# Moving the high and low copies of the token sums by one step, and the closing normalization onto ScalarE, in a two-layer encoder kernel

## The chip, the cores and the metric

The kernel runs on one core of a Trainium2 chip. The metric is the device time of one execution in microseconds (us): 1786.98 us is the median of three runs (1783.23, 1786.98 and 1788.59). A core has a matrix engine (TensorE; PE in the profile, its weight loads PEld), VectorE (DVE), ScalarE (ACT), GpSimd (POOL) and SyncE (SP). Each takes its own instructions in the order in which they were written. They meet at semaphores: an instruction adds to one when it ends, and another engine waits for a count.

## The reference, cut to what matters

The input is 512 tokens of 1024 values, fp32. There are two layers. Each adds half of a gated feed-forward block, then an attention block, then half of a second feed-forward block to the residual stream; at the end the stream is normalized once more:

```
for layer in range(2):
    x = x + 0.5 * swiglu_ffn(rms_norm(x, g1), w_gate_up1, w_down1)    # inner width 2816
    x = x + mixer(rms_norm(x, gm))       # layer 0: sliding window; layer 1: latent attention
    x = x + 0.5 * swiglu_ffn(rms_norm(x, g2), w_gate_up2, w_down2)
return rms_norm(x, final_norm)           # x / sqrt(mean(x^2) + 1e-6) * gain, for each token
```

`swiglu_ffn(x)` is `(silu(x @ wg) * (x @ wu)) @ wd`.

## The kernel before, in words

**Splits.** TensorE multiplies fp32 values that are split into a high half and a low rest. ScalarE makes the high half by a copy into a narrower type, VectorE makes the rest by subtracting the copy from the source, and three matmuls (high by high, high by low, low by high) stand for one. So each operand costs a ScalarE instruction and then a VectorE instruction that waits for it.

**Units and periods.** Each of the four feed-forward blocks (f = 0 to 3) is cut into 30 units: units 0 to 9 are "gate" units (one 128-wide tile of gate and up columns), 10 to 13 "down" units, 14 to 21 gate, 22 to 25 down, 26 to 29 gate. A unit of two by two blocks is multiplied with seven products instead of eight (a Strassen scheme), numbered 1 to 7, each of 12 matmuls of 128x256. The work goes in periods: in period u, TensorE runs product 1 and 2 of unit u, 4 of unit u-1, 6 of u, 3 of u-1, 5 and 7 of u. Only in the two periods that open a run of down units (10 and 22, `opening`) do 3 of u-1 and 6 of u stand the other way round. Products (1, 2, 4, ...) of one unit accumulate in a few PSUM banks, and between them VectorE or ScalarE read the bank; a product waits for these readers.

**What ScalarE and VectorE do in a period.** Six weight fills (FA, FB, FU, FC, FD, FE; weights of the seven products) are split: high on ScalarE (`high_fill`, L947), low on VectorE (`low_fill`, L1323). GpSimd issues the DMAs that add weight blocks into the fill buffers. For a gate unit ScalarE copies three products out of PSUM (`s_1` L1089 after product 1, `u_2` L1107 after 6, `u_3` L1131 after 7: the third sum's copy), and VectorE adds the next product to them (L1607, L1547, and `finish`, L1575, which needs `u_3`). VectorE multiplies the gate by the norm (`normed_gate`, L1526), ScalarE takes its silu (L1073), VectorE multiplies on (L1532, L1538, L1567). For a down unit VectorE adds the product to the residual stream (`x_added`, L1513).

**Token sums.** The hidden rows (y) that the down units read need sums of their four blocks. In periods 3, 5, 7, 9 and 14, 17, 19, 21 (`COMBINED`), VectorE forms these sums (`mix`, L1333, L1337, L1341), and they are split like all else: `high_mixed` on ScalarE (L976, 128x1024) and `low_mixed` on VectorE (L1356). The products 4 to 7 of the down units 10 to 13 and 22 to 25 wait for the low halves.

The order at the end of such a period u, which the change touches, is this. ScalarE: silu of unit u-1, FD high, `high_mixed`, `u_3`; then in period u+1 FB high, FU high, a copy for the next fills, `s_1`. VectorE: `normed_gate` of u-1, FD low, `low_mixed`; then in period u+1 `finish` of u, FB low, FU low, L1607.

**The end.** The last block writes its result in token order: TensorE makes eight banks (four tiles of 128 tokens, two halves of 512 columns), c over six weight blocks for tiles 0 and 1 together, then tiles 2 and 3 one after the other. VectorE has meanwhile turned the residual stream into token order with sixteen transposes (`x_turned`, L1508): two each in periods 26 and 27, twelve after the last unit. Then, for each tile, VectorE adds the bank to the stream (L1918) and multiplies by the gain (L1920), for both halves; ScalarE squares and sums (L1285); VectorE adds the two sums (L1923), GpSimd takes the power -1/2 (L889), VectorE refines it (L1926, L1928) and scales both halves (L1930). SyncE sends a tile out once it is scaled; of the last tile ScalarE's queue sends the second half.

Of the kernel before, what the change touches and what calls it, by code (L numbers as in the profile page):

```python
# [9 lines left out]
ALU = mybir.AluOpType  # L10
# [60 lines left out]
P_FILL = {1: FA, 2: FA, 6: FB, 5: FU, 4: FC, 3: FD, 7: FE}  # L71


def first_fills(f):

    plain = [FU, FC, FA] if f % 2 else [FA, FU, FC]
    return [(k, 0) for k in plain] + [(k, 1) for k in ([FA, FU] if f == 0 else [FU, FA]) + [FB, FE]]
# [33 lines left out]
def opening(u):  # L111

    return UNITS[u][0] == "D" and UNITS[u - 1][0] == "G"


def product_order():
    out = [(q, 0) for q in (2, 5, 4)] + [(q, 1) for q in (1, 2, 5, 6, 7)]
    for u in range(2, NU):
        late = [(3, u - 1), (6, u)] if opening(u) else [(6, u), (3, u - 1)]
        out += [(1, u), (2, u), (4, u - 1)] + late + [(5, u), (7, u)]  # L120
    return out + [(4, NU - 1), (3, NU - 1)]


# [92 lines left out]
def combine_count(f, q, hidden):  # L216

    return 3 * PAIRED * f + (PAIRED if hidden else 0) + q + 1
# [146 lines left out]
def build(nc, x, gains, weights, a_sinks, consts, out):  # L365
# [3 lines left out]
    with ExitStack() as ctx:  # L369
# [3 lines left out]
        def sem(name):  # L373
            return ctx.enter_context(nc.semaphore(name))
# [93 lines left out]
        def x_final(t, half):  # L468

            return x_f[:, 2 * t + half, :]  # L470
# [109 lines left out]
        tok_mean = sem("tok_mean")  # L580
        tok_step = sem("tok_step")
        tok_out = sem("tok_out")

        block = ctx.enter_context(nc.Block())

# [307 lines left out]
        def _(act):  # L893
# [181 lines left out]
            def ffn(f):  # L1075
                end = SEG_AT[f + 1]
                begin(f)
                for u in range(1, NU):
# [44 lines left out]
                    high_fill(f, FD, u)  # L1123
                    if u == NU - 1:
                        high(SEG_AT[f] + 1, end)
                    if q is not None:
                        high_mixed(y_mix, combine_count(f, q, True), q % PAIRED)
                    if gate:
                        act.wait_ge(prod_done, product_count(f, 7, u))
                        act.wait_ge(e_5, at)  # L1130
                        a.activation(u_3, b[:, 0:HN], ACT.Copy).then_inc(e_7, 1)  # L1131
                for t in PLAIN[NU][:-1]:
                    hidden_high(f, t)
                high(SEG_AT[f] + 2, end)
# [144 lines left out]
            n = ffn(3)  # L1279
            for i in range(AHEAD, LAST):  # L1280
                high(n + i, len(BLOCKS))
            for i in range(TT):
                for half in range(2):
                    act.wait_ge(tok_x, 2 * i + half + 1)
                    a.activation(xg[:, half, :], x_final(i, half), ACT.Square, scale=D ** -0.5,  # L1285
                                 accum_out=sm[:, half, 0, i:i + 1]).then_inc(tok_sq, 1)
            act.wait_ge(tok_out, 2 * TT)
            act.dma_start(out[0, S - P:S, S:D], o_stage[:, (TT - 1) * D + S:TT * D]).then_inc(y_out, 16)

# [2 lines left out]
        def _(dve):  # L1292
# [217 lines left out]
            def x_added(c, half, src):  # L1510

                at = xT[:, c, half * HN:(half + 1) * HN]
                return v.scalar_tensor_tensor(at, src, -0.5 if c < PAIRED else 0.5, at, ALU.mult, ALU.add)  # L1513
# [70 lines left out]
            def ffn(f, m):  # L1584
                end = SEG_AT[f + 1]
                begin(f, m)
                for u in range(1, NU):
# [6 lines left out]
                    if opening(u):  # L1594
                        dve.wait_ge(prod_done, product_count(f, 1, u))
                        x_added(UNITS[u][2], 0, b).then_inc(e_1, 1)
                    low_fill(f, FU, u + 1)
                    if u > 1 and UNITS[u - 1][0] == "D":
                        finish_late(f, u - 1)
# [46 lines left out]
                    low_fill(f, FC, u)  # L1646
                    if q is not None:
                        mix(q % 2, k, 2)
                    if not gate:
                        dve.wait_ge(prod_done, product_count(f, 6, u))  # L1650
                        x_added(c0, 1, b).then_inc(e_6, 1)
# [12 lines left out]
                    low_fill(f, FD, u)  # L1664
                    if u == NU - 1:
                        low(SEG_AT[f] + 1, end)
                    if q is not None:
                        low_mixed(y_mix, k, q % PAIRED)
                    if f == FFNS - 1 and DOWN_END[1] < u < NU - 2:
                        i = u - DOWN_END[1] - 1  # L1670
# [227 lines left out]
            n = ffn(3, M_F)  # L1898
            for i in range(AHEAD, LAST):
                low(n + i, len(BLOCKS))  # L1900
            x_turned(range(2 * (NU - 3 - DOWN_END[1]), TT * TT))

            def tok_done(ins):

# [3 lines left out]

            dve.wait_ge(gain_in, 16)
            dve.wait_ge(xt_done, TT * TT)  # L1910
            for i in range(TT):
                one = slice(i, i + 1)
                o = [o_stage[:, (2 * i + half) * S:(2 * i + half + 1) * S] for half in range(2)]
                for half in range(2):
                    at = 2 * i + half
                    x_t = x_final(i, half)
                    dve.wait_ge(tok_full, at + 1)
                    v.scalar_tensor_tensor(x_t, TOK[at][:, :], -0.5, x_t, ALU.mult, ALU.add).then_inc(tok_x, 1)  # L1918
                    dve.wait_ge(tok_x, at + 1)
                    last = v.tensor_tensor(o[half], x_t, sq[:, half, :], ALU.mult)  # L1920
                tok_done(last)
                dve.wait_ge(tok_sq, 2 * i + 2)  # L1922
                v.tensor_scalar(st[:, 0, one], sm[:, 0, 0, one], sm[:, 1, 0, one], EPS, ALU.add, ALU.add  # L1923
                                ).then_inc(tok_mean, 1)
                dve.wait_ge(pow_done, count["stat"] + i + 1)
                tok_done(v.scalar_tensor_tensor(st[:, 2, one], st[:, 1, one], st[:, 1, one], st[:, 0, one],  # L1926
                                                ALU.mult, ALU.mult))
                tok_done(v.tensor_scalar(st[:, 4, one], st[:, 2, one], -0.5, 1.5, ALU.mult, ALU.add))  # L1928
                for half in range(2):
                    v.tensor_scalar(o[half], o[half], st[:, 4, one], st[:, 1, one], ALU.mult, ALU.mult  # L1930
                                    ).then_inc(tok_out, 1)


        @block.tensor
        def _(pe):
# [101 lines left out]
            def ffn(f, m, ready):  # L2037
                for c, up in PLAIN_START if f == 0 else PLAIN_ORDER:
                    if f > 0 and c == PAIRED - 1 and up:
                        sums(m, KD)  # L2040
                    plain_pair(f, c, up)
                if f > 0:
                    pe.wait_ge(evac_done, ready)
                product(f, 1, 1)
                product(f, 2, 1)
                if f > 0:
                    spread(m + 1)
                product(f, 5, 1)
                product(f, 6, 1)
                if f == 0:  # L2050
                    spread(m + 1)
                product(f, 7, 1)
                for u in range(2, NU):
                    product(f, 1, u)
                    product(f, 2, u)
                    product(f, 4, u - 1)
                    if opening(u):
                        product(f, 3, u - 1)
                        product(f, 6, u)
                    else:  # L2060
                        product(f, 6, u)
                        product(f, 3, u - 1)
                    product(f, 5, u)
                    product(f, 7, u)
                product(f, 4, NU - 1)
                product(f, 3, NU - 1)
                return SEG_AT[f]
# [352 lines left out]
```

## Time and profile before

| | us |
|---|---|
| median of three runs | 1786.98 |
| the profiled execution, its own time | 1787.7 |
| span in its profile | 1785.8 |
| TensorE (PE) busy | 1723.8 (97%) |
| TensorE weight loads (PEld) busy | 1612.4 (90%) |
| VectorE (DVE) busy | 1411.4 (79%) |
| ScalarE (ACT) busy | 1009.8 (57%) |
| GpSimd (POOL) busy | 434.9 (24%) |

The profiled execution is one execution; its time includes 1.9 us around the span. The granted clock of TensorE was 0.993 of full speed over the span. Busy time of TensorE counts matmuls that overlap in the pipeline, so 97% does not say that it ran at its peak. In the timeline the duration of an instruction reaches past the start of the next one on the same engine, so the step from start to start is shorter than the duration.

### The profile page before, as it was taken

Reading aid. Unit: us, or ns where it says so; the run is one execution under the profiler, and the core shown is the slowest. Engines: PE = TensorE matmul, PEld = TensorE weight load, DVE = VectorE, ACT = ScalarE, POOL = GpSimd, SP = SyncE. Lnnn points to the kernel's source line nnn. Section 1 sums busy time; section 2 is a strip of 40 time slices with the busy share of each in tenths; the row PEclk is TensorE's granted clock in tenths of the full one; section 3 lists DMA queues with packets and bytes.
Section 4 is the critical chain, followed back from the end, with each engine's and each line's share of the span. In section 5 each row is a group of like instructions: output and inputs, shape, how many; then the busy total and the mean of one; then the engine's idle time right before and its main releaser. Section 6 shows DMA issues by size and latency. Waiting matters only on the chain. (4 is left out here: it accounts for less than half of the span.)

```text
span 1785.8 us, 35301 instructions
## 1 busy us (share of the span) xinstructions
PE 1723.8 (97%) x12929; PEld 1612.4 (90%) x12929; DVE 1411.4 (79%) x2769; ACT 1009.8 (57%) x2008; POOL 434.9 (24%) x495
## 2 busy tenths in 40 slices
PE   8999999999999999999999999999999999999996
PEld 7999999977899999998999999987867889999995
DVE  6887887667778878867788788767897778878788
ACT  6564665446665655555665565543565556565552
POOL 2333333011023333330233333200000043333310
PEclk8999999999999999999999999999999999999998
DMA  6999899443449998994699989834112389998961
GB/s 189 203 202 212 193 200 237 100 116 90 135 104 201 199 218 196 202 220 128 132 205 201 212 200 203 195 100 120 28 41 60 124 182 200 208 214 194 209 160 48
DMA packets 170377, 293.80 MB, mean 165 GB/s; under 512 B 22689, under 2 KB 56670, under 8 KB 170206
## 3 DMA queue, kind: packets, MB, share of 16 engines
q0 software_dynamic: 66816, 121.66, 39.8%
q1 hardware_dynamic: 101824, 168.13, 31.0%
q8 instruction: 105, 1.72, 0.4%
q10 hardware_dynamic: 1566, 1.74, 0.3%
q14 instruction: 66, 0.54, 0.1%
HBM read 163.29 MB, written 2.10 MB: 93 GB/s over the span
## 5 line engine op out<-in xcount | busy, mean ns | idle before, releaser
L2004 PE MATMUL bank<-h_all,w_all 128*128 128x256 f32 x2352 | 671.9, 286 | 23.7 <-ACT work L1131 11.3
L2005 PE MATMUL bank<-h_all,w_all 128*128 128x256 f32 x2352 | 665.9, 283 | 0.0
L2006 PE MATMUL bank<-h_all,w_all 128*128 128x256 f32 x2352 | 665.8, 283 | 0.0
L829 POOL DMA_DIRECT2D work<-r_all x348 | 306.6, 1021 | 964.1 <-DVE w_all L1323 589.6
L2004 PEld LDWEIGHTS bank<-h_all,w_all 128*128 128x128 f32 x2352 | 451.3, 192 | 35.1 <-DVE w_all L1323 20.1
L2005 PEld LDWEIGHTS bank<-h_all,w_all 128*128 128x128 f32 x2352 | 451.6, 192 | 0.0
L2006 PEld LDWEIGHTS bank<-h_all,w_all 128*128 128x128 f32 x2352 | 451.6, 192 | 0.0
L1323 DVE TENSOR_TENSOR w_all<-work,w_all 128x512 fp32r<-128x512 f32 x352 | 234.0, 687 | 106.7 <-ACT w_all L947 106.1
L1323 DVE TENSOR_TENSOR w_all<-r_all,w_all 128x512 fp32r<-128x512 f32 (+1 forms) x356 | 300.0, 864 | 2.5 <-ACT w_all L947 0.4
L947 ACT ACTIVATE w_all<-r_all 128x512 fp32r<-128x512 f32 (+1 forms) x356 | 266.5, 768 | 58.2 <-PE bank L2006 56.8
L947 ACT ACTIVATE w_all<-work 128x512 fp32r<-128x512 f32 x352 | 209.4, 622 | 101.9 <-PE bank L2006 55.3
L2004 PE MATMUL bank<-y_all,w_all 128*128 128x256 f32 x896 | 254.1, 284 | 12.0 <-DVE w_all L1323 12.0
L2005 PE MATMUL bank<-y_all,w_all 128*128 128x256 f32 x896 | 253.5, 283 | 0.0
L2006 PE MATMUL bank<-y_all,w_all 128*128 128x256 f32 x896 | 253.5, 283 | 0.0
L1073 ACT ACTIVATE work<-work 128x256 f32<-128x256 f32 x168 | 69.9, 416 | 301.0 <-DVE work L1526 301.0
L2004 PEld LDWEIGHTS bank<-y_all,w_all 128*128 128x128 f32 x896 | 171.9, 192 | 13.4 <-DVE w_all L1323 13.4
L2005 PEld LDWEIGHTS bank<-y_all,w_all 128*128 128x128 f32 x896 | 172.0, 192 | 0.0
L2006 PEld LDWEIGHTS bank<-y_all,w_all 128*128 128x128 f32 x896 | 172.0, 192 | 0.0
L1513 DVE SCALAR_TENSOR_TENSOR xT<-bank,xT 128x256 f32<-128x256 f32 x224 | 92.0, 420 | 58.7 <-PE bank L2006 57.7
L838 POOL DMA_DIRECT2D r_all<-r_all x116 | 103.5, 893 | 129.8 <-issue 129.8
L1955 PE MATMUL bank<-y_all,w_all 128*128 128x512 f32 x272 | 106.9, 393 | 0.0
L1957 PE MATMUL bank<-y_all,w_all 128*128 128x512 f32 x272 | 106.0, 390 | 0.0
(226 smaller groups left out, 2673.3 us busy)
## 6 DMA issues: line engine op xcount, KB each, us to landing
work<-r_all POOLq DMA_DIRECT2D x348, 256.0 KB, 4.7
r_all<-ffn_gu SPq DMA_DIRECT2D x88, 512.0 KB, 5.0
r_all<-r_all POOLq DMA_DIRECT2D x116, 256.0 KB, 6.5
r_all<-ffn_gu SPq DMA_DIRECT2D x88, 256.0 KB, 6.0
work<-ffn_gu SPq DMA_DIRECT2D x88, 256.0 KB, 5.1
r_all<-ffn_d SPq DMA_DIRECT2D x32, 512.0 KB, 5.0
x_f<-ffn_e SPq DMA_DIRECT2D x24, 384.0 KB, 5.3
work<-ffn_d SPq DMA_DIRECT2D x32, 256.0 KB, 4.3
```

Of the source, the lines that this page charges most:

```text
L829: pool.dma_start(chain[g % CHAIN], plain[(u + 2) % 3][:, part * S:(part + 1) * S], accum_op=ALU.add).then_inc(chain_sum[g % CHAIN], 16)
L838: pool.dma_start(single[u % SINGLE], plain[(u + 2) % 3][:, 0:S], accum_op=ALU.add).then_inc(single_sum[u % SINGLE], 16)
L947: a.activation(hi, src, ACT.Copy).then_inc(fill_hi, 1)
L1073: a.activation(buf, buf, ACT.Silu).then_inc(silu_done, 1)
L1323: v.tensor_tensor(lo, src, hi.bitcast(F32), ALU.subtract).then_inc(fill_lo, 1)
L1513: return v.scalar_tensor_tensor(at, src, -0.5 if c < PAIRED else 0.5, at, ALU.mult, ALU.add)
L1955: t.matmul(b[:, :], wh, hi[:, c, :], start=c == 0, stop=False)
L1957: last = t.matmul(b[:, :], wl, hi[:, c, :], start=False, stop=c == k - 1)
L2004: t.matmul(o, wh, xh, start=c == 0 and not on, stop=False, skip_group_check=on)
L2005: t.matmul(o, wh, xl, start=False, stop=False, skip_group_check=on)
L2006: last = t.matmul(o, wl, xh, start=False, stop=c == PAIRED - 1, skip_group_check=on)
```

## The change

It does three things. First, in all eight periods with token sums ScalarE copies `u_3` first and makes `high_mixed` after it, and VectorE makes `low_mixed` one period later: after `finish` and FB low (and, in an opening period, after the first `x_added`), ahead of FU low. Second, the opening periods get the common order of products: 6 of u ahead of 3 of u-1. Third, the end: VectorE no longer scales the output. It forms the last factor in one more small instruction, and ScalarE scales both halves by it, behind the squares of the next tile; the gain products of VectorE no longer follow each sum at once, and one of the twelve late transposes moves into period 28.

```diff
+def mixed_late(u):
+    return u in COMBINED
...
-        late = [(3, u - 1), (6, u)] if opening(u) else [(6, u), (3, u - 1)]
-        out += [(1, u), (2, u), (4, u - 1)] + late + [(5, u), (7, u)]
+        out += [(1, u), (2, u), (4, u - 1), (6, u), (3, u - 1), (5, u), (7, u)]
...
# ScalarE, period u
-                    if q is not None:
+                    if q is not None and not mixed_late(u):
                         high_mixed(y_mix, combine_count(f, q, True), q % PAIRED)
                     if gate:
                         act.wait_ge(prod_done, product_count(f, 7, u))
                         act.wait_ge(e_5, at)
                         a.activation(u_3, b[:, 0:HN], ACT.Copy).then_inc(e_7, 1)
+                    if mixed_late(u):
+                        high_mixed(y_mix, combine_count(f, q, True), q % PAIRED)
...
# ScalarE, the end
+            def scaled_out(i):
+                act.wait_ge(tok_rms, i + 1)
+                act.wait_ge(tok_o, 2 * i + 2)
+                for half in range(2):
+                    o = o_stage[:, (2 * i + half) * S:(2 * i + half + 1) * S]
+                    a.activation(o, o, ACT.Copy, scale=st[:, 5, i:i + 1]).then_inc(tok_out, 1)
             for i in range(TT):
                 for half in range(2):
                     act.wait_ge(tok_x, 2 * i + half + 1)
                     a.activation(xg[:, half, :], x_final(i, half), ACT.Square, scale=D ** -0.5,
                                  accum_out=sm[:, half, 0, i:i + 1]).then_inc(tok_sq, 1)
+                if i > 0:
+                    scaled_out(i - 1)
+            scaled_out(TT - 1)
...
# VectorE, period u
                     if opening(u):
                         dve.wait_ge(prod_done, product_count(f, 1, u))
                         x_added(UNITS[u][2], 0, b).then_inc(e_1, 1)
+                    if mixed_late(u - 1):
+                        q = COMBINED[u - 1]
+                        low_mixed(y_mix, combine_count(f, q, True), q % PAIRED)
                     low_fill(f, FU, u + 1)
...
+                    if f == FFNS - 1 and u == NU - 2:
+                        x_turned(range(4, 5))
...
-                    if q is not None:
+                    if q is not None and not mixed_late(u):
                         low_mixed(y_mix, k, q % PAIRED)
...
# VectorE, the end
-            x_turned(range(2 * (NU - 3 - DOWN_END[1]), TT * TT))
+            x_turned(range(5, TT * TT))
...
+                v.tensor_scalar(st[:, 5, one], st[:, 4, one], st[:, 1, one], None, ALU.mult).then_inc(tok_rms, 1)
...
+            for i in range(TT):
+                token_sum(i, 0)     # L1918 before
+                token_sum(i, 1)
+                token_gain(i, 0)    # L1920
+                token_mean(i)       # L1923, waits for both sums of squares
+                token_gain(i, 1)
+                token_factor(i)     # L1926, L1928 (wait for the power), then the new factor
```

## Rows read from the trace of the kernel before

**Rows 1.** Waits of TensorE, 545 to 632, then 689 to 756 us: total, times, longest.
```profile
PE bank L2004 <- DVE w_all L1323: 2.0, 4, 1.5
PE bank L2004 <- ACT work L1131: 1.2, 3, 0.9
...
PE bank L2004 <- DVE w_all L1323: 1.8, 3, 1.5
PE bank L2004 <- ACT work L1131: 0.5, 2, 0.4
```

**Rows 2.** All waits of VectorE, 545 to 632; then the longest, 1717 to 1747 us.
```profile
DVE w_all L1323 <- ACT w_all L947: 8.0, 8, 1.0
DVE y_all L1356 <- ACT y_all L976: 1.0, 4, 0.3
...
DVE w_all L1323 <- ACT w_all L947: 2.0, 2, 1.0
```

**Rows 3.** Waits of the whole run: VectorE's for the high token sums.
```profile
DVE y_all L1356 <- ACT y_all L976: 7.2, 28, 0.3
```

**Rows 4.** Timeline, VectorE, periods 5 and 6, 7, and 10 (f=1): start, duration, instruction.
```profile
572.20 0.69 DVE L1323 TENSOR_TENSOR w_all<-work,w_all 128x512 fp32r<-128x512 f32 x1 [1.00 <-ACT w_all L947]
573.16 1.23 DVE L1356 TENSOR_TENSOR y_all<-work,y_all 128x1024 fp32r<-128x1024 f32 x1 [0.27 <-ACT y_all L976]
574.30 0.42 DVE L1575 TENSOR_TENSOR work<-bank,work 128x256 f32<-128x256 f32 x1
574.63 1.28 DVE L1323 TENSOR_TENSOR w_all<-work,w_all 128x512 fp32r<-128x512 f32 x2
575.84 0.42 DVE L1607 TENSOR_TENSOR work<-bank,work 128x256 f32<-128x256 f32 x1
...
593.17 0.69 DVE L1323 TENSOR_TENSOR w_all<-work,w_all 128x512 fp32r<-128x512 f32 x1 [1.00 <-ACT w_all L947]
...
622.42 0.42 DVE L1513 SCALAR_TENSOR_TENSOR xT<-bank,xT 128x256 f32<-128x256 f32 x1
```

**Rows 5.** Timeline, ScalarE, the same end of period 5.
```profile
572.07 1.05 ACT L976 ACTIVATE y_all<-work 128x1024 fp32r<-128x1024 f32 x1
573.02 0.36 ACT L1131 ACTIVATE work<-bank 128x256 f32<-128x256 f32 x1
573.28 1.15 ACT L947 ACTIVATE w_all<-work 128x512 fp32r<-128x512 f32 x2
```

**Rows 6.** Timeline, TensorE: product 7 of unit 10 (f=1), and the last matmul.
```profile
622.94 0.35 PE L2004 MATMUL bank<-y_all,w_all 128*128 128x256 f32 x1 [1.49 <-DVE w_all L1323]
...
1770.54 0.39 PE L2363 MATMUL bank<-h_all,y_all 128*128 128x512 f32 x1
```

**Rows 7.** Timeline, VectorE, the end: transposes, first tile, last tile.
```profile
1747.34 15.18 DVE L1508 STREAM_TRANSPOSE x_f<-xT 32x1024 f32<-32x1024 f32 x12
1762.61 0.69 DVE L1918 SCALAR_TENSOR_TENSOR x_f<-bank,x_f 128x512 f32<-128x512 f32 x1
...
1765.50 0.21 DVE L1923 TENSOR_SCALAR st<-sm 128x1 f32<-128x1 f32 x1
1766.40 0.22 DVE L1926 SCALAR_TENSOR_TENSOR st<-st 128x1 f32<-128x1 f32 x1 [0.69 <-POOL st L889]
...
1766.85 1.00 DVE L1930 TENSOR_SCALAR r_all<-r_all,st 128x512 f32<-128x512 f32 x2
...
1777.98 0.68 DVE L1918 SCALAR_TENSOR_TENSOR x_f<-bank,x_f 128x512 f32<-128x512 f32 x1
...
1782.16 1.00 DVE L1930 TENSOR_SCALAR r_all<-r_all,st 128x512 f32<-128x512 f32 x2
```

**Rows 8.** Timeline, ScalarE, the second square of the first tile.
```profile
1764.67 0.63 ACT L1285 ACTIVATE xg<-x_f 128x512 f32<-128x512 f32 x1 [0.60 <-DVE x_f L1918]
1765.20 0.19 ACT L1285 ACTIVATION_READ_ACCUMULATOR xg<-x_f 128x1 f32 x1
```

**Rows 9.** Instructions grouped by line and form: ScalarE's scaled copy of 128x512 (busy, mean ns).
```profile
L988 ACT ACTIVATE work<-xT,gT 128x512 f32<-128x512 f32 x24 | 17.1, 714 | 9.1 <-DVE xT L1434 9.1
```

More of the change, by code:

```diff
@@ L582, in build @@
         tok_out = sem("tok_out")
+        tok_o = sem("tok_o")
+        tok_rms = sem("tok_rms")
         block = ctx.enter_context(nc.Block())
@@ L1910, in _, with token_sum, token_gain, token_mean @@
             dve.wait_ge(xt_done, TT * TT)
-            for i in range(TT):
-                one = slice(i, i + 1)
[L1913 to L1921, printed above, removed]
+            def token_sum(i, half):
+                at = 2 * i + half
+                x_t = x_final(i, half)
+                dve.wait_ge(tok_full, at + 1)
+                v.scalar_tensor_tensor(x_t, TOK[at][:, :], -0.5, x_t, ALU.mult, ALU.add).then_inc(tok_x, 1)
+            def token_gain(i, half):
+                at = 2 * i + half
+                dve.wait_ge(tok_x, at + 1)
+                v.tensor_tensor(o_stage[:, at * S:(at + 1) * S], x_final(i, half), sq[:, half, :], ALU.mult
+                                ).then_inc(tok_o, 1)
+            def token_mean(i):
+                one = slice(i, i + 1)
                 dve.wait_ge(tok_sq, 2 * i + 2)
@@ L1924, in _, with token_factor @@
                                 ).then_inc(tok_mean, 1)
+            def token_factor(i):
+                one = slice(i, i + 1)
                 dve.wait_ge(pow_done, count["stat"] + i + 1)
@@ L1928, in _ @@
                 tok_done(v.tensor_scalar(st[:, 4, one], st[:, 2, one], -0.5, 1.5, ALU.mult, ALU.add))
-                for half in range(2):
-                    v.tensor_scalar(o[half], o[half], st[:, 4, one], st[:, 1, one], ALU.mult, ALU.mult
-                                    ).then_inc(tok_out, 1)
+                v.tensor_scalar(st[:, 5, one], st[:, 4, one], st[:, 1, one], None, ALU.mult).then_inc(tok_rms, 1)
[6 more added lines that the diff above has]
+                token_factor(i)
         @block.tensor
@@ L2056, in ffn @@
                     product(f, 4, u - 1)
[L2057 to L2062, printed above, removed]
+                    product(f, 6, u)
+                    product(f, 3, u - 1)
                     product(f, 5, u)
```

## The prediction

> **What bounds the kernel now.** I read the table of busy times first, then the waits of TensorE and of VectorE in two stretches of one feed-forward block, then the timeline of the engines around the moved instructions, and last the timeline of the end.
>
> TensorE is busy for 97% of the span, so its gaps look like all there is to win. Inside the two stretches that hold seven of the eight periods with token sums, it waits 2.0 + 1.2 and 1.8 + 0.5 us [rows 1]: for `u_3` (L1131), which `high_mixed` holds up, and for VectorE's low halves (L1323), of which the product 7 of the opening period is the largest, 1.49 us [rows 6]. The reader should not stop at the waiting engine but ask what its releaser was doing. From 545 to 632 us, periods 3 to 10, VectorE waits for ScalarE alone: eight times 1.0 us for FD high (L947) and four times 0.25 us for `high_mixed` [rows 2]. No wait for TensorE is among them. So VectorE goes round on its own, one instruction behind the other, and the time of such a stretch is the length of VectorE's chain; TensorE is the one that follows. FD low of period 5 starts at 572.20 and that of period 7 at 593.17 [rows 4]: a pair of periods takes 20.97 us because VectorE's chain is that long. The last wait of VectorE, that of L1513 at 622.42 to 622.84, releases product 7 of unit 10 at 622.94 [rows 4, 6], so the whole delay of the chain reaches TensorE there.
>
> The end is a chain too: VectorE's transposes, then four tiles, 5.12 us each (1762.61 to 1777.98 are three [rows 7]), while TensorE was done at 1770.9 [rows 6].
>
> **First part: `u_3` first, `low_mixed` a step later.** No instruction is added or removed in these periods; what changes is where VectorE waits. I go along period 5 [rows 4, 5].
>
> Before: FD low starts at 572.20. VectorE's steps from start to start are 0.605 us for a fill of 512 columns (574.63 to 575.84 holds two), 0.33 for `finish` (574.30 to 574.63) and 1.14 for `low_mixed` (573.16 to 574.30). So VectorE is free at 572.81, waits 0.35 us until `high_mixed` ends at 573.12, does `low_mixed`, `finish` and two fills, and is at L1607 at 575.84.
>
> After: ScalarE starts `u_3` at 572.07 in place of `high_mixed`; the two together take as long as before, so FB high still starts at 573.28 and ends some 0.62 us later, at 573.90 (mean of the two in the pair of 1.15 us, which overlap by about 0.1). VectorE is free at 572.81, does `finish` (`u_3` is there from 572.43) and is free at 573.14. Now comes FB low, which needs FB high: it starts at 573.93, after 0.79 us without work. In the old order `low_mixed` filled this very time. Then FB low to 574.53, `low_mixed` to 575.67, FU low to 576.28: L1607 starts 0.43 us later than before. The wait of 0.79 us has taken the place of the one of 0.35.
>
> What is queued behind that wait is all of VectorE's period: L1607, the norms, the next fills, and through them ScalarE's silu and FD high of the next period. What the order of ScalarE gains (`u_3` 0.95 us earlier, FB low 0.7 us earlier) goes to TensorE, which then waits less at product 4 and more at a later one; as VectorE never waits for it there, nothing comes back.
>
> The chain is as tight wherever `low_mixed` waits for `high_mixed`: 28 times in the run [rows 3], seven a block (all but period 14, where both are on time and VectorE's slack takes the delay). 28 times 0.43 is **12.0 us** more. Bounds: not below 0 if slack that I do not see covers the new wait, up to 28 x 0.79 = 22 if the old wait stayed as well; the steps above leave no room for either, so I take 9.8 (28 x 0.35) to 14 as its own range. GpSimd's DMA issues for later fills hang on FB low and FU low; one comes earlier, the other 0.43 us later, which is the same delay counted once.
>
> **Second part: product 6 ahead of 3 in opening periods.** Product 6 of unit 10 needs all low token sums, and these now come a period later: after FD low, `finish`, the wait, FB low, the first `x_added` (0.33) and `low_mixed` (1.23), 3.9 us behind the start of FD low. TensorE reaches product 6 earlier and stands there. I cost that at nothing: product 7 has to wait for L1513 in any case, and L1513, at 622.85 then, lies 8.7 us behind FD low of period 9 (572.20 + two pairs of 20.97 = 614.14), so product 6 has 4.8 us to be done in. If that cover were gone, it would be some 1.5 us, TensorE's present wait in an opening [rows 6], in each of eight.
>
> **Third part: the end.** From the first sum of a tile: the second sum starts 0.61 later; the two squares on ScalarE follow the first sum's landing at 0.73 and take 0.72 each (1764.67 to 1765.39 [rows 8]), done at 2.17; the mean is 0.11 behind (1765.50), at 2.28; the refinement 0.90 behind that (1765.50 to 1766.40, GpSimd's power in it), at 3.18; two small steps of 0.45 together (1766.40 to 1766.85) lead to the new factor at 3.63 [rows 7]. With 0.12 for that small instruction (half of such a step, an estimate) the next tile starts at 3.75. The four gain products and sums lie beside the squares and the power. 5.12 - 3.75 = 1.37, three times: 4.1 us less. ScalarE's scaling lies beside the next tile for three tiles; in the last it is on the path. Two copies of 0.71 us [rows 9], the second 0.62 behind, end 1.33 us after 3.82, at 5.15. Before, the last scaling ended 5.18 us after its tile's start (1783.16 - 1777.98): no gain. The output of the third tile now leaves some 3.4 us into the last one and can hold up the last transfers by 0 to 0.3 us; I take 0.1.
>
> For multiplications the Trainium skill ("ScalarE: Activation LUTs", Rules for kernel authors) says to use VectorE and not ScalarE. The trace agrees on the single instruction (0.71 against 0.50 us [rows 7, 9]); by the rule alone, with ScalarE's pair on the path of all four tiles, the end would gain 1.3 us less.
>
> The moved transpose takes 15.18 / 12 = 1.27 us from the end. It goes into period 28, but from 1717 to 1747 us VectorE's longest waits are again the two of 1.0 us for ScalarE's FD high [rows 2], so it lengthens a chain that has no slack by what it takes away later: 0, with 1.27 at most to be gained. The end in sum: **-4.0 us**, from -3.0 to -5.5. TensorE's last product, some 1770.9 + 1.2, is still ahead of the last tile's sums at 1773.8.
>
> **The sum.** +12.0 - 4.0 = +8.0 us. The profiled execution took 1787.7 us (1785.8 of span and 1.9 around it), 0.7 above the median of the runs. On the median: 1786.98 + 8.0 = 1795.0 us. Its own range is 1791 to 1799.
>
> **The rivals.** About 0.3%, 5.4 us, is what a measurement of this kernel can tell from no change.
>
> A, faster: TensorE's waits count, not VectorE's chain. Then the waits for `u_3` go, 1.2 + 0.5 us a block [rows 1], four times 1.7 = 6.8, and the end gains 4.0: 1776.2 us. For it: TensorE is 97% busy and names `u_3` as what it waits for. Against it: VectorE has no wait for TensorE over a whole stretch [rows 2], so a TensorE that waits less at one product waits more at the next. It decides from the point where VectorE has 0.43 us a pair to spare. The Trainium skill ("Perfetto Trace Analysis", Optimization Strategy) advises this way: look for the gaps of the most contended engine, and make what it waits for start sooner. No run here shows yet which of the two holds.
>
> B, no change: the new wait is covered (FB high ready sooner, or FB low's earlier landing pulling the next DMAs and fills forward), and only the end counts: 1783.0 us, -0.2%. For it: FB low does land 0.7 us earlier. Against it: FB high stands behind `high_mixed` on ScalarE, whatever came before.
>
> C, slower still: product 6's wait for the low token sums is not covered, 1.49 us [rows 6] in each of eight openings, 12 us on top: 1807 us. Against it: the 4.8 us above.
>
> **How the numbers follow.** The forecast 0.66, A 0.09, B 0.15, C 0.10. The range 1782.5 to 1799 takes in B and leaves out A, C and a little of the forecast, some 0.2. Slower by over 0.3% (above 1792.3): C and most of the forecast, 0.67. Within 0.3%: most of B and the forecast's low edge, 0.21. Faster: A and a part of B, 0.12.
>
> **What would show it.** In the profile after, the wait of VectorE at L1356's counterpart should be gone and FB low should wait 0.7 to 0.8 us for ScalarE's FB high after each of 28 `finish`; FD low of periods 5 and 7 should lie 21.4 us apart; TensorE should wait at product 6 of units 10 and 22 for `low_mixed`; the four tiles should lie 3.75 us apart, and the transposes after the last unit should end as far from the last product as now. If the pair of periods stays at 20.97 us or gets shorter, the first part is wrong, and the forecast with it.

## The result, and the profile after

The changed kernel took 1797.15 us (median of six runs, 1794.47 to 1800.08), the kernel before 1785.01 us in the runs beside it. The ratio is 1.0068, with a 95% interval of 1.0056 to 1.0081: slower by 12.1 us. The forecast was slower by 8.0.

The page of the kernel after begins so:

```profile
span 1794.7 us, 35306 instructions
## 1 busy us (share of the span) xinstructions
PE 1720.3 (96%) x12929; PEld 1612.3 (90%) x12929; DVE 1407.7 (78%) x2765; ACT 1010.1 (56%) x2016; POOL 436.0 (24%) x495
```

Busy times tell nothing of 12 us. The waits do. These are VectorE's and TensorE's waits of the kernel after in the first run of token sums of block f=1 (545 to 634 us), the answer to [rows 1, 2] (total, times, longest):

```profile
DVE w_all L1342 <- ACT w_all L953: 10.9, 12, 1.0
...
PE bank L2044 <- ACT work L1095: 3.0, 3, 1.0
PE bank L2044 <- DVE w_all L1342: 2.5, 2, 1.8
```

VectorE had eight waits of 1.0 us for FD high and four of 0.25 us for the high token sums. It now has twelve, all for ScalarE's high halves: the four for the sums are gone and four longer ones have come. TensorE no longer waits for `u_3`; it waits more, and at other places: 5.5 us in this stretch where it was 3.2. (In the kernel after, L1342 is `low_fill`, L1594 `finish`, L1375 `low_mixed`, L1532 `x_added` and L1629 the old L1607 on VectorE; on ScalarE L953 is `high_fill`, L982 `high_mixed` and L1095 `s_1`.)

VectorE's timeline of the kernel after, end of period 5 and start of period 6, and FD low of period 7 (start, duration, instruction), beside [rows 4]:

```profile
573.37 0.69 DVE L1342 TENSOR_TENSOR w_all<-work,w_all 128x512 fp32r<-128x512 f32 x1 [1.00 <-ACT w_all L953]
573.98 0.42 DVE L1594 TENSOR_TENSOR work<-bank,work 128x256 f32<-128x256 f32 x1
575.11 0.69 DVE L1342 TENSOR_TENSOR w_all<-work,w_all 128x512 fp32r<-128x512 f32 x1 [0.71 <-ACT w_all L953]
575.71 1.22 DVE L1375 TENSOR_TENSOR y_all<-work,y_all 128x1024 fp32r<-128x1024 f32 x1
576.85 0.69 DVE L1342 TENSOR_TENSOR w_all<-work,w_all 128x512 fp32r<-128x512 f32 x1
577.45 0.42 DVE L1629 TENSOR_TENSOR work<-bank,work 128x256 f32<-128x256 f32 x1
...
594.80 0.69 DVE L1342 TENSOR_TENSOR w_all<-work,w_all 128x512 fp32r<-128x512 f32 x1 [1.00 <-ACT w_all L953]
```

FD low, `finish`, then 0.71 us of waiting ahead of FB low, and only then `low_mixed`, which used to fill that time. This wait stands 28 times in the run, always behind `finish`. From FD low to L1629 it is 4.08 us; the old L1607 came 3.64 us behind FD low [rows 4]. From FD low of period 5 to that of period 7 it is 21.43 us; it was 20.97.

TensorE's timeline of the kernel after, products 6 and 7 of unit 10 in the same block, and product 7 of unit 22, beside [rows 6]:

```profile
619.08 0.36 PE L2044 MATMUL bank<-y_all,w_all 128*128 128x256 f32 x1 [0.66 <-DVE w_all L1342]
...
625.48 0.36 PE L2044 MATMUL bank<-y_all,w_all 128*128 128x256 f32 x1 [1.82 <-DVE w_all L1342]
...
751.22 0.35 PE L2044 MATMUL bank<-y_all,w_all 128*128 128x256 f32 x1 [1.81 <-DVE w_all L1342]
```

The wait at product 7 of an opening was 1.49 us and is 1.8, with another one of 0.66 ahead of it. The rows name the fill's line (L1342); what product 7 waits for last is `x_added` (L1532), which ends at 625.38, 0.10 us ahead of it. What follows that longer wait shows in windows of 6 us from product 7 on. The columns are busy times and instructions of TensorE, its weight loads, VectorE, ScalarE and GpSimd, then the granted TensorE clock, the DMA share and GB/s; first the four windows after units 22 (f=1), 10 and 22 (f=2) and 10 (f=3) of the kernel after:

```profile
751.20:757.20 6.00, 5.98 (x37) 6.00 (x38) 4.51 (x10) 3.02 (x6) 1.77 (x2) 0.72 0.91 236
980.10:986.10 6.00, 5.99 (x37) 6.00 (x38) 4.47 (x10) 3.02 (x6) 1.77 (x2) 0.72 0.90 231
1107.30:1113.30 6.00, 5.96 (x50) 5.99 (x51) 4.86 (x12) 4.08 (x7) 1.75 (x2) 1.00 0.90 237
1546.80:1552.80 6.00, 5.99 (x37) 6.00 (x38) 4.42 (x10) 3.02 (x6) 1.75 (x3) 0.72 0.88 230
```

and one such window of the kernel before:

```profile
973.90:979.90 6.00, 6.00 (x50) 6.00 (x51) 4.86 (x12) 4.08 (x7) 1.77 (x2) 1.00 1.01 247
```

In three of the eight openings the granted clock fell behind product 7: 37 matmuls in the time of 50, although TensorE is "busy" all the time. Inside such a window the clock is at its lower level:

```profile
752.00:755.00 3.00, 3.00 (x16) 3.00 (x15) 1.92 (x4) 2.98 (x6) 0.00 (x0) 0.50 0.99 270
```

A granted clock of 0.50 is 1.2 in place of 2.4 GHz. From product 1 of the opening unit to that two units later it is 24.7 us in these three openings and 23.2 in the other five: 1.5 us each, 4.5 in all. None of the eight windows of the kernel before has less than 1.00.

The end of the kernel after, VectorE's timeline of one tile, beside [rows 7]:

```profile
1777.14 0.21 DVE L1953 TENSOR_SCALAR st<-sm 128x1 f32<-128x1 f32 x1 [0.21 <-ACT xg L1301]
1777.27 0.68 DVE L1946 TENSOR_TENSOR r_all<-x_f,sq 128x512 f32<-128x512 f32 x1
1778.43 0.22 DVE L1960 SCALAR_TENSOR_TENSOR st<-st 128x1 f32<-128x1 f32 x1 [0.47 <-POOL st L895]
...
1779.00 1.28 DVE L1940 SCALAR_TENSOR_TENSOR x_f<-bank,x_f 128x512 f32<-128x512 f32 x2
...
1782.92 1.28 DVE L1940 SCALAR_TENSOR_TENSOR x_f<-bank,x_f 128x512 f32<-128x512 f32 x2
```

and GpSimd's in the same stretch:

```profile
1777.44 0.95 POOL L895 TENSOR_TENSOR st<-st,mhalf 128x1 f32<-128x1 f32 x1 [35.63 <-DVE st L1953]
1781.38 0.93 POOL L895 TENSOR_TENSOR st<-st,mhalf 128x1 f32<-128x1 f32 x1 [2.99 <-DVE st L1953]
```

Tiles lie 3.92 us apart (1779.00 to 1782.92); they lay 5.12. From the mean to the refinement's first step it is 1.29 us and was 0.90 [rows 7]: GpSimd's power takes 0.93 to 0.95 us while VectorE's gain product (L1946, 1777.27) runs beside it. It had taken 0.54 to 0.57.

### The profile page after: what moved, and what is told of

It reads as the page before. It is cut to its first block and busy times, and to the rows that moved or that the text cites. A ratio compares the mean times of both kernels' runs of the same rounds, so it can differ in the third digit from the quotient of the medians.

```text
span 1794.7 us, 35306 instructions
## 1 busy us (share of the span) xinstructions
PE 1720.3 (96%) x12929; PEld 1612.3 (90%) x12929; DVE 1407.7 (78%) x2765; ACT 1010.1 (56%) x2016; POOL 436.0 (24%) x495
## 5 line engine op out<-in xcount | busy, mean ns | idle before, releaser
L1342 DVE TENSOR_TENSOR w_all<-work,w_all 128x512 fp32r<-128x512 f32 x352 | 236.3, 688 | 127.2 <-ACT w_all L953 126.8
L953 ACT ACTIVATE w_all<-r_all 128x512 fp32r<-128x512 f32 (+1 forms) x356 | 266.2, 769 | 66.6 <-PE bank L2046 65.5
L1342 DVE TENSOR_TENSOR w_all<-r_all,w_all 128x512 fp32r<-128x512 f32 (+1 forms) x356 | 300.4, 864 | 2.9 <-ACT w_all L953 0.4
L2044 PE MATMUL bank<-y_all,w_all 128*128 128x256 f32 x896 | 258.4, 288 | 19.8 <-DVE w_all L1342 19.8
L953 ACT ACTIVATE w_all<-work 128x512 fp32r<-128x512 f32 x352 | 208.2, 621 | 92.6 <-PE bank L2046 57.1
L2045 PE MATMUL bank<-y_all,w_all 128*128 128x256 f32 x896 | 256.1, 286 | 0.0
L2046 PE MATMUL bank<-y_all,w_all 128*128 128x256 f32 x896 | 256.0, 286 | 0.0
L2044 PEld LDWEIGHTS bank<-y_all,w_all 128*128 128x128 f32 x896 | 174.1, 194 | 22.9 <-DVE w_all L1342 22.6
L2046 PEld LDWEIGHTS bank<-y_all,w_all 128*128 128x128 f32 x896 | 174.4, 195 | 0.0
L2045 PEld LDWEIGHTS bank<-y_all,w_all 128*128 128x128 f32 x896 | 174.3, 195 | 0.0
L1532 DVE SCALAR_TENSOR_TENSOR xT<-bank,xT 128x256 f32<-128x256 f32 x224 | 92.3, 420 | 61.8 <-PE bank L2046 61.0
```

The costliest lines, as they stand in the source:

```text
L953: a.activation(hi, src, ACT.Copy).then_inc(fill_hi, 1)
L1342: v.tensor_tensor(lo, src, hi.bitcast(F32), ALU.subtract).then_inc(fill_lo, 1)
L2044: t.matmul(o, wh, xh, start=c == 0 and not on, stop=False, skip_group_check=on)
L2045: t.matmul(o, wh, xl, start=False, stop=False, skip_group_check=on)
L2046: last = t.matmul(o, wl, xh, start=False, stop=c == PAIRED - 1, skip_group_check=on)
```

## The experiments

All runs were timed beside the kernel before on the same chip. The table gives the time from the start of a unit's product 1 to that of a later unit's, in block f=1, read from TensorE's timeline; 10.08 us a unit is the time of its products with no wait.

```
units      before  e1     after  e2     e4     e5     e6     e10
6 to 8     20.98   20.96  21.42  21.42  20.90  20.74  20.62  20.16
8 to 9     10.88   10.89  11.34  11.34  10.83  10.67  10.54  10.08
10 to 11   12.17   12.17  13.14  13.58  12.09  11.63  11.52  11.53
11 to 12   10.08   10.08  10.08  11.10  10.09  10.08  10.08  10.08
20 to 21   10.90   10.88  11.33  11.33  10.82  10.66  10.55  10.09
22 to 23   12.40   12.35  13.94  14.31  12.08  11.65  11.52  11.52
23 to 24   10.08   10.09  10.76  10.38  10.08  10.08  10.08  10.07
```

**The third part alone: e1_end.** Against the changed kernel, the edit puts the token sums and the product order back as they were:

```diff
-def mixed_late(u):
-    return u in COMBINED
...
+        late = [(3, u - 1), (6, u)] if opening(u) else [(6, u), (3, u - 1)]
```

Expected:

> The third part alone: the four tiles of the end with ScalarE's scaling and the transpose moved into period 28; the token sums and the product order are those of before. Chain theory (VectorE's own round sets the time; the end is a chain of its own): a pair of periods stays at 20.97 us, tiles lie 3.9 us apart as in the changed kernel, period 28 is 1.4 us longer, the stretch behind the last unit 4.8 us shorter, in all -3.4 us against before, about 1781.6 us. The granted TensorE clock stays at 1.00 in every opening. Rival (the end hangs on something else, such as the last outputs): 0, about 1785. If the changed kernel's dips of the granted clock came from the end or from the program's size, they would show here too.

Measured: 1781.21 us beside 1784.72, ratio 0.9982 (0.9973 to 0.9992), -3.5 us. Pairs stay at 20.96, product 7's wait at 1.49 us, the granted clock behind it at 1.00 in all eight openings, and the tiles lie 3.92 us apart on average. So the end gives 3.5 us and has no part in the loss or in the clock.

**The first part alone: e2_sums.** Only the places of `u_3`, `high_mixed` and `low_mixed` change; openings keep their order and the end is the old one.

```diff
+                    if mixed_late(u - 1):
+                        q = COMBINED[u - 1]
+                        low_mixed(y_mix, combine_count(f, q, True), q % PAIRED)
                     low_fill(f, FU, u + 1)
...
-                    if q is not None:
+                    if q is not None and not mixed_late(u):
                         low_mixed(y_mix, k, q % PAIRED)
```

> The first part alone: u_3 ahead of high_mixed and low_mixed one step later; openings keep product 3 ahead of 6 and the end is that of before. Chain theory: every pair of periods takes 21.42 us in place of 20.97, FB low waits 0.8 us for FB high, 28 times 0.43 = +12 us (+10 to +14), about 1796 us, with the granted clock at 1.00 in the openings if its dips come from the new product order, and up to some 4 us more if they come from the first part. Rival A (TensorE's waits count): -7 us, about 1778. Rival D (most of the loss of the changed kernel is the granted clock in its openings, not VectorE's round): pairs of periods near 20.97 and a total within 4 us of before.

Measured: 1805.89 us, ratio 1.0119 (1.0098 to 1.0139): +21.2 us, above all that was expected. The pairs are 21.42 us, as by the chain, with the same twelve waits of VectorE. Rival A is off by 28 us. What lies above the 12 is in the openings. TensorE's wait at product 7 of unit 10 in block f=3, the same to 0.01 us in all eight openings:

```profile
1554.87 0.55 PE L2014 MATMUL bank<-y_all,w_all 128*128 128x256 f32 x1 [2.73 <-DVE w_all L1330]
```

and windows of 6 us behind three of them (f=3 unit 10, f=2 unit 22, f=1 unit 22) in the same run:

```profile
1554.90:1560.90 6.00, 6.00 (x28) 6.00 (x29) 3.81 (x9) 3.02 (x6) 1.62 (x3) 0.50 0.85 225
1114.80:1120.80 6.00, 5.97 (x50) 6.00 (x51) 4.86 (x12) 4.08 (x7) 2.14 (x3) 1.00 0.94 240
758.80:764.80 6.00, 6.00 (x38) 6.00 (x39) 4.38 (x10) 3.02 (x6) 1.62 (x2) 0.72 0.85 226
```

Behind six of the eight the granted clock is below 1.00. By the same two units as above they cost 1.4 to 1.5 us each and once 2.7, 10.0 us in all. That is 12 + 10 in the profiled execution, the slowest of the six (1810.72 us), beside the 21.2 between the medians. So the second part, the new order, takes a part of this back: in the changed kernel the wait of 2.73 us is split into 0.66 and 1.8 with products 6, 3 and 5 between, and three openings fall in place of six. The medians say the same: 21.2 - 3.5 = 17.7 us for the first and third parts alone, 12.1 with the second. That the split is the reason is argued; no run has the split alone.

**The second part alone: e3_order.**

```diff
-        late = [(3, u - 1), (6, u)] if opening(u) else [(6, u), (3, u - 1)]
-        out += [(1, u), (2, u), (4, u - 1)] + late + [(5, u), (7, u)]
+        out += [(1, u), (2, u), (4, u - 1), (6, u), (3, u - 1), (5, u), (7, u)]
```

> The second part alone: product 6 ahead of 3 in opening periods, all else as before. Chain theory: TensorE reaches product 7 at the same moment and waits 1.65 us there as before, product 6 finds the low token sums ready; periods 10 and 22 stay at 12.2 us, 1785 us (0 +- 1), granted clock 1.00. Rival G (the order has a price or a gain of its own): periods 10 and 22 differ from 12.2 us by over 0.3.

Measured: 1786.17 us beside 1783.67, ratio 1.0012 (1.0002 to 1.0022). Unit 10 to 11 takes 12.17 to 12.19 us in all four blocks and unit 22 to 23 takes 12.17 to 12.21 in three, so the order itself moves nothing there. In the fourth (f=2) unit 22 to 23 takes 12.67, over the 0.3 of rival G, but with a wait of 0.55 us at product 4, ahead of what the order touches; the kernel before takes 12.41 there, with 0.40 at the same place. One detail of the expectation fell: the wait at product 7 is 0.72 us, with another of 0.55 at product 6, not one of 1.5 whole. The 0.12% (2.5 us between the medians) is in no stretch that the order touches; it is below what I call a difference, and I leave it open.

**The wait alone: e8_long_wait.** The kernel before, with no part of the change:

```diff
                 dve.wait_ge(fill_hi, fill_count(f, kind, u))
+                if kind == FE and opening(u):
+                    step_done(v.tensor_tensor(lo, src, hi.bitcast(F32), ALU.subtract))
```

> The kernel before with nothing of the change; only in the eight opening periods VectorE does the low half FE twice, the same result, so that its sum that releases product 7 comes 0.9 to 1.0 us later and TensorE waits about 2.6 us there in place of 1.65. If the length of that wait alone brings the fall of the granted clock: half clock behind product 7 in 4 to 6 of the 8 openings, some 1.3 us each, in all 8 x 0.95 + 5 x 1.3 = +14 us, 1799. Rival I (the fall needs something else of the first part, such as ScalarE's order or the later sums): granted clock 1.00 behind every product 7 and +7.6 us, 1792.5.

Measured: 1800.30 us, ratio 1.0092 (1.0078 to 1.0106), +16.6 us. TensorE's wait at product 7 is 2.22 us in every opening (f=3 here), and the windows behind it (f=3 and f=2, unit 10) again differ:

```profile
1548.25 0.41 PE L2006 MATMUL bank<-y_all,w_all 128*128 128x256 f32 x1 [2.22 <-DVE w_all L1325]
...
1548.20:1554.20 6.00, 5.95 (x37) 5.98 (x38) 4.44 (x10) 3.02 (x6) 1.70 (x2) 0.72 0.87 224
982.20:988.20 6.00, 5.99 (x50) 6.00 (x51) 4.86 (x12) 4.09 (x7) 1.96 (x3) 1.00 0.94 243
```

Five of the eight openings have the fall, 1.5 us each; the longer wait itself costs 0.72 us eight times, which makes 13.2 of the 16.6; the two profiled executions differ by 13.5, so the rest is not in the openings. Rival I is out: a longer wait at this place is enough, without anything of the first part.

**`low_mixed` back ahead of FB low: e4_low_ahead.** The changed kernel with one move on VectorE:

```diff
                         finish(f, u - 1)
+                        if mixed_late(u - 1):
+                            q = COMBINED[u - 1]
+                            low_mixed(y_mix, combine_count(f, q, True), q % PAIRED)
                         low_fill(f, FB, u)
...
-                    if mixed_late(u - 1):
-                        q = COMBINED[u - 1]
-                        low_mixed(y_mix, combine_count(f, q, True), q % PAIRED)
                     low_fill(f, FU, u + 1)
```

> The changed kernel with one move: low_mixed goes ahead of FB low, behind finish, so that it again fills VectorE's time until FB high is there; u_3 stays first on ScalarE. Chain theory: the wait of FB low for FB high goes, VectorE waits some 0.15 us for high_mixed instead, L1607's counterpart starts 0.08 us earlier than before the change (28 times: -2 us) and the pair of periods returns to 20.8 to 21.0 us; with -3.4 us of the end about 1780 us (1778 to 1783), less whatever the granted clock costs in openings (up to +4). Rival D (the granted clock in the openings): with the same waits at product 7 of the openings the loss stays, about 1793. Rival E (FB low 0.7 us earlier was worth something to TensorE, and it is given back here): no better than the changed kernel, 1797.

Measured: 1780.29 us beside 1784.72, ratio 0.9980 (0.9971 to 0.9990). This one move is worth some 16 us against the changed kernel, 12 of the wait and 4.5 of the clock. VectorE's waits of this run, 545 to 626 us:

```profile
DVE w_all L1342 <- ACT w_all L953: 8.0, 8, 1.0
DVE y_all L1375 <- ACT y_all L982: 0.8, 4, 0.2
```

The four waits for FB high are gone and four of 0.2 us for `high_mixed` are back; pairs are 20.90, 0.08 shorter than before, as worked out; no opening has a fall. FB low is as late as before the change and it costs nothing: rival E is out. Rival D had fallen with e2, whose pairs are 21.42 us with no fall in them; e4 alone could not have told, since TensorE's wait at product 7 went down too, to 0.72 us. The new wait of FB low was most of the loss.

**Both copies one step further: e5_high_behind.**

```diff
                         high_fill(f, FB, u)
                         high_fill(f, FU, u + 1)
+                        if mixed_late(u - 1):
+                            q = COMBINED[u - 1]
+                            high_mixed(y_mix, combine_count(f, q, True), q % PAIRED)
                         single_copy(f, u + 2)
...
-                    if mixed_late(u):
-                        high_mixed(y_mix, combine_count(f, q, True), q % PAIRED)
...
+                    low_fill(f, FU, u + 1)
                     if mixed_late(u - 1):
                         q = COMBINED[u - 1]
                         low_mixed(y_mix, combine_count(f, q, True), q % PAIRED)
-                    low_fill(f, FU, u + 1)
```

> The changed kernel with both copies one step further back: high_mixed behind the FB and FU high halves of the next period, low_mixed behind FU low. FB low then finds FB high ready. Chain theory: the 0.8 us wait of FB low goes and nothing takes its place, VectorE's period with token sums is 0.35 us shorter than before by the wait removed, less about 0.1 for ScalarE's later s_1: 28 times -0.24 = -6.7 us, and -3.4 of the end, about 1775 us; pairs of periods near 20.7 us. Rival F (ScalarE is late next: high_mixed now stands ahead of s_1, silu and FD high, and VectorE waits longer at those): the gain is lost there, pairs at 20.97 or more, 1781 us or more. Rival E: no better than the changed kernel.

Measured: 1772.94 us, ratio 0.9942 (0.9929 to 0.9954), -11.8 us. VectorE's timeline of this run, periods 5 and 6:

```profile
566.95 0.69 DVE L1343 TENSOR_TENSOR w_all<-work,w_all 128x512 fp32r<-128x512 f32 x1 [1.00 <-ACT w_all L953]
567.56 0.42 DVE L1595 TENSOR_TENSOR work<-bank,work 128x256 f32<-128x256 f32 x1
567.90 1.28 DVE L1343 TENSOR_TENSOR w_all<-work,w_all 128x512 fp32r<-128x512 f32 x2
569.21 1.23 DVE L1376 TENSOR_TENSOR y_all<-work,y_all 128x1024 fp32r<-128x1024 f32 x1
570.35 0.42 DVE L1630 TENSOR_TENSOR work<-bank,work 128x256 f32<-128x256 f32 x1
```

From FD low to L1630 it is 3.40 us with no wait but the one ahead of FD low: 0.24 less than before, and the pair is 0.24 shorter (20.74). So the idea of the change pays once both copies stand where their waits are covered.

**`low_mixed` into the wait ahead of FD low: e6_low_in_wait.** Against e5:

```diff
-                    if mixed_late(u - 1):
+                    if mixed_late(u - 1) and opening(u):
...
+                    if mixed_late(u - 1) and not opening(u):
+                        low_mixed(y_mix, combine_count(f, COMBINED[u - 1], True), COMBINED[u - 1] % PAIRED)
                     low_fill(f, FD, u)
```

> The kernel with both copies behind (the run e5_high_behind), and in gate periods low_mixed goes further, to just ahead of FD low, where VectorE waits 1.00 us for ScalarE's FD high in each period; in opening periods it stays behind FU low. Chain theory: low_mixed's 1.14 us fill that wait and put FD low 0.1 to 0.2 us later, so a period with sums is about 1 us shorter on VectorE and TensorE sets the time: pairs of periods go from 20.75 to 20.2 to 20.3 us, single ones from 10.67 to 10.1, some 2 us a block, -6 to -8 us against that run, 1765 to 1767 us. Rival H (the later FD low and low_mixed's traffic cost what is won, or something else holds the period at 20.75): 1771 to 1774.

Measured: 1772.42 us beside 1783.67, ratio 0.9931 (0.9919 to 0.9944): hardly better than e5, so the expectation missed and rival H's range came. Pairs went from 20.74 to 20.62 only. VectorE's timeline of this run at the start of period 6 shows a new wait:

```profile
566.85 1.28 DVE L1343 TENSOR_TENSOR w_all<-work,w_all 128x512 fp32r<-128x512 f32 x2
569.01 0.42 DVE L1630 TENSOR_TENSOR work<-bank,work 128x256 f32<-128x256 f32 x1 [0.88 <-PE bank L2049]
```

and ScalarE's what stands ahead of it:

```profile
567.09 1.05 ACT L982 ACTIVATE y_all<-work 128x1024 fp32r<-128x1024 f32 x1
568.04 0.61 ACT L970 ACTIVATE r_all<-work 128x512 f32<-128x512 f32 x1
568.56 0.36 ACT L1098 ACTIVATE work<-bank 128x256 f32<-128x256 f32 x1
```

The row puts VectorE's wait down to TensorE, but the product that L1630 needs (2 of unit 6) ended at 567.39; L1630 also adds `s_1` (L1098), which ends at 568.92, behind `high_mixed` (L982). In the same block L1630 waits 0.88 us at 548.38, at 569.01 and at 589.63, once behind each sum: the chain ends on the next engine.

**`high_mixed` behind `u_2`, and both gain products first: e10_high_last.** Against e6, on ScalarE; the end is changed as in e7 below:

```diff
-                        if mixed_late(u - 1):
+                        if mixed_late(u - 1) and opening(u):
...
                         a.activation(u_2[u % 2], b[:, 0:HN], ACT.Copy).then_inc(e_6, 1)
+                    if mixed_late(u - 1) and not opening(u):
+                        high_mixed(y_mix, combine_count(f, COMBINED[u - 1], True), COMBINED[u - 1] % PAIRED)
```

> The run e6_low_in_wait with two more edits: in gate periods high_mixed goes from ahead of s_1 to behind u_2, where ScalarE has 2.8 us without work, and at the end both gain products stand ahead of the mean, as in e7_gains_first. If what held that run at 20.62 us a pair is ScalarE's high_mixed ahead of s_1 (VectorE waited 0.9 us for the sum behind s_1): that wait goes, pairs of periods 20.16 to 20.25 us, single ones 10.1 in place of 10.54, some 1.3 us a block and 5 in all, and the granted clock at 1.00 in the openings: 1766 to 1768 us. Rival (TensorE's own wait at product 6 of period 6 has another cause): pairs stay at 20.6, 1772.

Measured: 1760.28 us beside 1786.09, ratio 0.9864 (0.9845 to 0.9883), -25.8 us. TensorE's waits of this run, 538 to 620 us:

```profile
PE bank L2049 <- DVE w_all L1345: 1.2, 1, 1.2
PE bank L2049 <- ACT work L1098: 0.2, 1, 0.2
```

Pairs are 20.16 and single units 10.08: TensorE's own time. The gain over e6 is twice the 5 us expected: the steps add up to 2.4 to 2.8 us a block, since the units from 4 to 6 (0.6 to 0.9 us) and from 18 to 20 (0.47) were held by the same wait, and I had left them out. This version beats both kernels.

**What GpSimd's power costs: e7_gains_first.** The run e5 with two lines in another order:

```diff
-                token_mean(i)
                 token_gain(i, 1)
+                token_mean(i)
```

> The run e5_high_behind with both gain products of a tile ahead of its mean, so that VectorE does nothing beside GpSimd's power. If the gain product beside it is why GpSimd's power takes 0.93 us: 0.55 us again, mean to factor 0.90 us in place of 1.26, the mean itself 0.3 us later, and the tiles 3.85 to 3.9 us apart (3.92 before). Rival: the power takes 0.9 us whatever runs beside it, and the tiles lie 4.2 us apart. The whole time is that of e5_high_behind within 1.5 us.

A single execution took 1774.44 us, 1.5 above the median of e5. GpSimd's and VectorE's timelines of one tile of this run:

```profile
1759.82 0.55 POOL L895 TENSOR_TENSOR st<-st,mhalf 128x1 f32<-128x1 f32 x1 [3.29 <-DVE st L1954]
...
1759.53 0.21 DVE L1954 TENSOR_SCALAR st<-sm 128x1 f32<-128x1 f32 x1
1760.41 0.22 DVE L1961 SCALAR_TENSOR_TENSOR st<-st 128x1 f32<-128x1 f32 x1 [0.67 <-POOL st L895]
```

The power is back at 0.55 us and the refinement 0.88 us behind the mean. The mean comes later, so the tiles lie 3.84 us apart, a gain of 0.08 each: a cause shown, and little won.

## Why the prediction was right or wrong

**VectorE's chain: right, and to size.** The new wait ahead of FB low, worked out as 0.79 us without work, is 0.80 (575.11 less 573.98 and 0.33 for `finish`; the timeline, which counts `finish` to its last write, has 0.71) and stands 28 times. L1629 is 0.44 us later where 0.43 was forecast. (Rows 4 show no wait ahead of the L1513 at 622.42 that the prediction calls VectorE's last wait; it is the end of the chain, as the prediction uses it.) TensorE's timeline gives back the sum: the steps of the table above and that from 18 to 20, taken over the four blocks without the falls of the clock, are 3.0 to 3.2 us a block, 12.3 in all, against the 12.0 forecast. It does not give it back wait by wait: 18 to 20 takes 20.63 us where it took 20.66, and the openings (10 to 11, 22 to 23) are 0.7 to 1.0 us longer where one sum would be 0.43. From unit 12 to 24, which hold three of the sums, the growth is 1.13 to 1.36 us a block, against 3 x 0.43 = 1.29. e4 takes away that wait alone and the 12 us with it.

**TensorE's waits: the place half right.** They did go to a later product and come to nothing as gain. But at product 6 of the gate units that follow a sum it is `s_1` that they end on, 0.9 to 1.1 us after most sums and 0.25 in period 18, which I had not named, and at product 6 of an opening it is FB low (0.66 us); `low_mixed` holds up only the last three matmuls of that product, by 0.04 us.

**The opening: the step that failed.** "I cost that at nothing: product 7 has to wait for L1513 in any case" held for VectorE's time and for the cover of product 6 (rival C's 12 us did not come). It left out what a longer standstill does to TensorE itself. By the table of waits and falls below, the 1.49 us of before is on one side and the 1.8 of after on the other. What the runs showed in its place is the granted clock: this term, put at nothing, was 3 x 1.5 = 4.5 us in the profiled execution.

**The end: right in kind, 0.5 us too good.** The tile period came out at 3.92 in place of 3.75, because I took the refinement's 0.90 us from rows in which VectorE stood idle beside GpSimd, and put a gain product there: 1.26 to 1.29 us in place of 0.90, offset in part by the mean, which came at 2.09 in place of 2.28. -3.5 us in e1 for -4.0. The scaling on ScalarE, 1.3 us for its two copies, did lie beside the next tile, so the price from the rule on multiplications was not paid. (The prediction gives that price as 1.3 us; a pair of 1.33 us on the path of three more tiles would have been 4.0.) The moved transpose was worth nothing, as forecast: 1.4 us more in period 28 and 1.3 less behind it. One sign missed here: the transposes end 9.3 us ahead of the start of TensorE's last matmul and not 8.0 as before, as that matmul now comes 1.4 us later after unit 29.

**The sum.** 12.3 + 4.5 - 3.5 = +13.3 us, against +12.1 between the medians. Between the two profiled executions it is only +8.9: the other 4.4 lie ahead of unit 6 of a block (3.9) and in unit 28 of block f=0 (0.6), in stretches that vary without the change: unit 1 to 2 of block f=0 takes 13.74 us before, 13.88 in e1, 14.94 in e2, 12.54 in e4; unit 4 to 6 of block f=2 takes 21.77 before and 20.66 in e1, which has the old sums. That the single execution comes near the forecast of +8.0 is chance: the forecast lacked 4.5, and this execution lacks as much for another reason.

**The rivals.** B fell with the 28 waits that stand uncovered, C with product 7, which still starts 0.10 us behind `x_added`. A fell with e2 and e4. The Trainium skill ("Perfetto Trace Analysis", Optimization Strategy) says to find the gaps of the engine that one is optimizing for, and what blocks it. Followed one step, from TensorE's gap to `u_3`, it gave the change its order; the waits of VectorE show that the gap was the end of another engine's chain. e10 is the same rule followed to the end of that chain: each time what stood in the queue of the remaining wait's releaser was moved.

## What to carry to other kernels

Ask of each gap of the busiest engine whether the engine that ends it ever waits for the busy one; if it doesn't, as VectorE in periods 3 to 10 here, the gap is a remainder, and only an instruction less, or a wait less, on the other engine's chain changes the time. An instruction that is moved out of a wait leaves a hole: write down what stood behind it and when that is ready; the same two copies at six places made pairs of 20.98 (before), 21.42, 20.90, 20.74, 20.62 and 20.16 us. And price a longer wait of TensorE by the granted clock behind it, not by its length alone.

## What the runs showed of the hardware

**A wait of TensorE and the granted clock.** In each kernel the wait at product 7 has one length in all eight openings. By that length, and the windows of 6 us behind it for the kernels before, after, e2, e5 and e8:

```
wait at product 7   kernel            openings with a granted clock below 1.00
1.22 us             e5                0 of 8
1.49 us             before            0 of 8
1.8 us              after             3 of 8
2.22 us             e8_long_wait      5 of 8
2.73 us             e2_sums           6 of 8
```

In e6, e7 and e10 (1.21 us) and in e3 and e4 (0.72 us, behind one of 0.55 to 1.24 at product 6) no opening falls either. A fall costs 1.4 to 1.5 us here (once 2.7), about as much as the wait. Each count is of one profiled execution, and executions differ: of e2's six, the two with a granted clock of 0.992 and 0.993 over the span took 1799.4 and 1799.5 us, the four at 0.986 and 0.987 took 1805.1 to 1810.7. Why one opening falls and the next, with the same wait, does not, these runs do not tell.

**GpSimd beside VectorE.** The same power on 128x1 takes 0.54 to 0.57 us alone and 0.92 to 0.95 with a product of two 128x512 operands on VectorE beside it, in five kernels (after, e1, e4, e5 and e6). The Trainium skill ("GPSIMD Engine Reference", Specifications) says that GpSimd's way to SBUF is shared with VectorE and contended by VectorE's instructions with two SBUF inputs; the runs agree, and give its price for a tiny instruction: 0.38 us.
